# A hybrid decoder trunk in two passes: the second pass's input is loaded into a spare buffer and normalized beside the first pass's output

## The edit

A buffer XN is laid over the top of the overlaid region. After the fence that ends the first pass's feed-forward, SyncE loads the next pass's input into XN; the final norm and the stores follow as before; then squares, sums and norm read XN and write H, and GpSimd copies XN into X. The load and norm at the head of the second pass are gone.

```diff
+    off[0] = max(endA, endB, endF) - 8 * TP * 4
+    assert off[0] >= region + 42496
+    XN = alloc("XN", [128, 8, TP], F32)
...
-    def rms_rstd(ct):
+    def rms_rstd(ct, src=None, sname="X"):
+        src = X if src is None else src
...
-    def norm_chunk(ct, sec_scale, sec_shift, ch, rsk):
+    def norm_chunk(ct, sec_scale, sec_shift, ch, rsk, src=None, sname="X"):
...
-    def norm_to_H(ct, sec_scale, sec_shift, pre=None):
+    def norm_to_H(ct, sec_scale, sec_shift, pre=None, src=None, sname="X"):
...
     for p in range(NPASS):
         tiles = pass_tiles(p)
         last = p == NPASS - 1
-        if p > 0:
-            load_x(p)
-        if p > 0:
-            for ct in tiles:
-                norm_to_H(ct, 1, 0)
...
         P.fence()
+        if not last:
+            for ch in range(8):
+                P.dma("sp", XN[:, ch, :], dram["xT"][:, ch, (p + 1) * TP:(p + 2) * TP], writes=[("XN", ch, 0), ("XN", ch, 1)])
         for ct in tiles:
             rs, rk = rms_rstd(ct)
...
         if p == 0:
             P.dma("pool", dram["yT"][:, :, T:T + NS * TS], X[:, :, TP:TP + NS * TS], reads=[("X", ch, 2) for ch in range(8)])
+        if not last:
+            for ct in pass_tiles(p + 1):
+                norm_to_H(ct, 1, 0, src=XN, sname="XN")
+            for ch in range(8):
+                P.op("pool", lambda e, ch=ch: e.tensor_copy(out=X[:, ch, 0:TP], in_=XN[:, ch, :]), reads=[("XN", ch, 0), ("XN", ch, 1)], writes=[("X", ch, 0), ("X", ch, 1)])
```

More of the change, by code:

```diff
@@ L510, in rms_rstd @@
             sq = SQ[:, ch % 2, 0:ct.cn]
-            P.op("act", lambda e, ch=ch, sq=sq: e.activation(out=sq, in_=ct.flat2(X, ch), func=AF.Square), reads=[("X", ch, ct.idx)], writes=[("SQ", ch % 2)])
+            P.op("act", lambda e, ch=ch, sq=sq: e.activation(out=sq, in_=ct.flat2(src, ch), func=AF.Square), reads=[(sname, ch, ct.idx)], writes=[("SQ", ch % 2)])
             P.op("pe", lambda e, ch=ch, sq=sq: e.matmul(PSB[b][:, 0:ct.cn], lhsT=ONES, rhs=sq, start=(ch == 0), stop=(ch == 7)),
@@ L518, in rms_rstd @@
         return rs, rk
-    def norm_chunk(ct, sec_scale, sec_shift, ch, rsk):
+    def norm_chunk(ct, sec_scale, sec_shift, ch, rsk, src=None, sname="X"):
+        src = X if src is None else src
         rs, rk = rsk
         tb, tk = nexttb()
-        P.op("dve", lambda e: e.tensor_tensor(out=ct.tmp(tb), in0=ct.flat(X, ch), in1=ct.tmp(rs), op=ALU.mult),
-             reads=[("X", ch, ct.idx), rk], writes=[tk])
+        P.op("dve", lambda e: e.tensor_tensor(out=ct.tmp(tb), in0=ct.flat(src, ch), in1=ct.tmp(rs), op=ALU.mult),
+             reads=[(sname, ch, ct.idx), rk], writes=[tk])
         affine(ct, ct.flat(H, ch), ct.tmp(tb), sec_scale, sec_shift, ch, [tk], [("H", ch, ct.idx)])
-    def norm_to_H(ct, sec_scale, sec_shift, pre=None):
-        rsk = pre if pre is not None else rms_rstd(ct)
+    def norm_to_H(ct, sec_scale, sec_shift, pre=None, src=None, sname="X"):
+        rsk = pre if pre is not None else rms_rstd(ct, src, sname)
         for ch in range(8):
-            norm_chunk(ct, sec_scale, sec_shift, ch, rsk)
+            norm_chunk(ct, sec_scale, sec_shift, ch, rsk, src, sname)
     hr = lambda k, ct: ct.flat2(H, k)
```

## What the kernel has to compute

```python
mod = silu(c) @ w_ada + b_ada          # shift1, scale1, gate1, shift2, scale2, gate2
h = rmsnorm(x, g_norm1) * (1 + scale1) + shift1
z = h @ w_in                           # conv branch, recurrent branch, two merge gates
...                                    # 31-tap conv + layernorm + silu; 4-tap conv + gated scan
x = x + gate1 * (merged @ w_out)
h = rmsnorm(x, g_norm2) * (1 + scale2) + shift2
up = causal_dwconv3(h @ w_up)          # split into g, v
x = x + gate2 * ((gelu(g) * v) @ w_down)
y = rmsnorm(x, g_final)
```

## Where the time went without the edit

| | |
|---|---|
| time, median of 2 runs (range) | 2128.13 us (2126.47 to 2129.79) |
| the profiled execution: time, span | 2121.32 us, 2119.7 us |
| busy PE, DVE, ACT, POOL | 80%, 43%, 49%, 5% |
| TensorE's mean granted clock, cores 0 to 3 and 4 to 7 | 0.894 to 0.895, 0.900 to 0.902 of full speed |
| chain that ended last, by engine | PE 71%, DVE 14%, ACT 6%, issue 4%, DMA 4% |
| X<-xT loads | 17 issues, 512 KB each, 12.9 us to landing (median) |
| yT<-X stores | 17 issues, 512 KB each, 7.4 us to landing (median) |
| POOL copy of 128x352 f32 (L559) | 482 ns |
| granted clock, window 1130 to 1140 us, and 1195 to 1215 us | 0.50, 0.91 |

### Profiler output for the unedited kernel

How to read it: one execution, slowest core, us unless ns; L and a number is a source line. 1 busy time by engine, 2 the same in 40 slices (tenths; PEclk the granted TensorE clock), 3 DMA queues, 4 the chain that set the end, 5 groups by cost and what they waited for, 6 DMA issues and landing times.

```text
span 2119.5 us, 28040 instructions; the slowest of 8 cores (2104.0 to 2119.7 us)
## 1 busy us (share of the span) xinstructions
PE 1703.6 (80%) x8804; PEld 784.7 (37%) x8804; DVE 901.0 (43%) x1426; ACT 1032.1 (49%) x1578; POOL 96.3 (5%) x437
## 2 busy tenths in 40 slices
PE   2589795996369789999993789969844979999993
PEld 0245442443124344445441234424311423444441
DVE  0532113458843534443353433234496342433444
ACT  4533347468643444445543421273775445555542
POOL 2020000000000000000001000000000000000000
PEclk9999997998579789999995799979986988999996
DMA  6734332442124323333235320034312542334433
GB/s 211 213 120 138 119 91 59 120 118 58 41 80 125 92 70 114 106 100 107 84 99 155 113 89 1 4 87 129 107 54 63 140 119 76 119 120 119 118 92 119
DMA packets 71280, 216.77 MB, mean 102 GB/s; under 512 B 7856, under 2 KB 14016, under 8 KB 70752
## 3 DMA queue, kind: packets, MB, share of 16 engines
q1 hardware_dynamic: 67856, 199.26, 32.4%
q0 software_dynamic: 3280, 15.72, 2.1%
HBM read 202.76 MB, written 12.19 MB: 101 GB/s over the span
## 4 chain that ended last, share of the span: by engine, by line
PE 71%; DVE 14%; ACT 6%; issue 4%; DMA 4%; DVEq 0%; SPq 0%; POOL 0%; ACTq 0%; POOLq 0%
PE psb L414 47%; PE psb L591 11%; PE psb L852 6%; PE psb L430 3%; DVE BT L736 2%; DVE GT L524 2%; DVE GT L674 1%; DMA yT<-X 1%; DMA X<-xT 1%; DVE H L492 1%; DVE BT L723 1%; DMA WS<-w_ada 1%; DVE BT L724 1%; PE psb L512 1%; ACT SQ L511 1%
## 5 line engine op out<-in xcount | busy, mean ns | idle before, releaser
L414 PE MATMUL psb<-H,WB 128*128 128x512 bf16 (+1 forms) x4000 | 785.0, 356 | 46.0 <-DVE H L492 18.0
L414 PEld LDWEIGHTS psb<-H,WB 128*128 128x128 bf16 x4000 | 365.8, 99 | 455.9 <-issue 105.6
L385 ACT ACTIVATE WB<-WS 128x1024 bf16<-128x1024 f32 (+3 forms) x448 | 391.4, 890 | 179.0 <-PE psb L414 125.1
L591 PE MATMUL psb<-UC,DG 128*128 128x512 bf16 (+1 forms) x1240 | 242.2, 355 | 23.9 <-DVE DG L585 23.9
L504 DVE SCALAR_TENSOR_TENSOR X<-psb,MOD,X 128x512 f32<-128x512 f32 x224 | 166.1, 750 | 126.9 <-PE psb L414 110.7
L818 ACT ACTIVATE UPB<-psb 128x512 bf16<-128x512 f32 (+1 forms) x240 | 123.4, 533 | 190.4 <-PE psb L414 190.4
L857 DVE SCALAR_TENSOR_TENSOR GV<-psb,PV,FT 128x512 bf16<-128x512 f32 (+1 forms) x120 | 78.1, 669 | 311.8 <-PE psb L852 272.1
L414 PE MATMUL psb<-GV,WB 128*128 128x512 bf16 (+1 forms) x960 | 184.7, 355 | 0.0
L591 PEld LDWEIGHTS psb<-UC,DG 128*128 128x128 bf16 x1240 | 113.2, 98 | 144.2 <-issue 34.0
L852 PE MATMUL psb<-UPB,DG 128*128 128x512 bf16 (+1 forms) x720 | 141.6, 348 | 19.8 <-DVE DG L842 19.8
L512 PE MATMUL psb<-SQ,ONES 128*128 128x512 bf16 (+1 forms) x120 | 55.4, 490 | 100.3 <-ACT SQ L511 99.2
(11 more groups left out here) (117 smaller groups left out, 1293.7 us busy)
## 6 DMA issues: line engine op xcount, KB each, us to landing
WS<-w_in SPq DMA_DIRECT2D x104, 512.0 KB, 4.2
WS<-w_up SPq DMA_DIRECT2D x96, 512.0 KB, 4.4
WS<-w_ada SPq DMA_DIRECT2D x48, 512.0 KB, 4.6
WS<-w_dn SPq DMA_DIRECT2D x96, 256.0 KB, 2.8
WS<-w_ro SPq DMA_DIRECT2D x32, 320.0 KB, 4.9
X<-xT SPq DMA_DIRECT2D x17, 512.0 KB, 12.9
yT<-X POOLq DMA_DIRECT2D x17, 512.0 KB, 7.4
WS<-w_co SPq DMA_DIRECT2D x16, 512.0 KB, 4.4
```

The lines of the kernel that those rows point to most:

```text
L385: P.op("act", lambda e, ss=ss, sb=sb, kc=kc: e.activation(out=WB[:, sb, 0:kc * 128], in_=WS[:, ss, 0:kc * 128], func=AF.Copy), reads=[("ws ...
L414: P.op("pe", lambda e, b=b, k=k, ct=ct, w=w: e.matmul(PSB[b][:, 0:ct.cn], lhsT=w[:, k, :], rhs=rhs_fn(k, ct), start=(k == 0), stop=(k == k ...
L591: P.op("pe", lambda e, ch=ch, j=j, dsl=dsl, ct=ct, b=b: e.matmul(PSB[b][:, 0:ct.cn], lhsT=DG[:, dsl, j, :], rhs=ct.halo_r(UC, ch, 30, j), ...
```

## Expected

Between the passes TensorE waits for final scaling, the store's release of X, and the new input's load, squares and norm. 2128 - 25 (norm ending earlier) + 1 (copies) = 2104 us, range 2094 to 2114.

## On the chip

New time over old: 0.9891, so faster.

| | before | after |
|---|---|---|
| time, median | 2124.88 us (10 runs) | 2102.98 us (11 runs) |
| ratio, 95% interval | | 0.9891 (0.9872 to 0.9911) |
| profiled execution: time, span | 2121.32, 2119.7 us | 2105.55, 2103.8 us |
| span, median of cores 4 to 7 of that execution | 2104.3 us | 2082.0 us |
| chain that ended last: PE, DMA | 71%, 4% | 72%, 2% |

The kernel is faster by 1.1%, some 23 us (19 to 27), so the change stays within 2%. In some executions of every kernel the cores of one die have a lower granted clock and take longer: the ratio leaves those executions out and the medians do not, and stretches within an execution are compared on cores without it.

The account below looks back on a forecast made before the run.

Parts of the forecast that it names:

- The load lies in the spare buffer ahead of its first reader: At the pass boundary: load released at the fence, about 1119, 4.2 MB at 314 GB/s in some 13 us, there by about 1134.
- The store leaves the path: Between the passes: the wait for the result's store to let go of buffer X, 17.74 us in the chain, goes.
- The factors for the norm come at 1148.8, 25.5 us earlier: After the final norm's exponential at 1140.94: each tile's squares, sums and root take 7.8 us, factors ready about 1148.8 and 1156.6.
- VectorE needs the same 20.2 us to norm sixteen chunks: Second pass's first norm: VectorE takes 20.2 us as before and ends at about 1169, 25 us earlier.
- The copies cost 1 us, through the small halo copies behind them: Eight GpSimd copies into X, 1.4 us each, delay halo copies and VectorE's first UC write to about 1170; 1 us off the gain.
- The other side: At the boundary: large copies and VectorE's norm each take twice their length, projections wait past 1194, kernel ends at about 2135 us.

## Looking back

### Why the prediction was right

It named 2104 us, 24 less than the 2128 of the first two runs; measured were 2102.98 us, and 23 us less by the ratio 0.9891. The main cause, in one sentence: the next input is now loaded while the final norm runs and the transfer engines had been all but idle (2 and 16 GB/s), and not behind it beside the store, so the run of waits between the passes, from the final norm's first square to the start of the projections (the boundary), fell from 75.7 to 54.9 us on the profiled core. The mechanism was right. That the number came within about 1 us is in part luck: the first two runs lay 3 us above the median of all ten, 2124.88 us, and against that median the gain was 21.9 us and not 24; the boundary gave 20.8 us on that core and 19 to 22 on the eight.

- *The load lies in the spare buffer ahead of its first reader.* Right, with less room than said. Predicted was 13 us of transfer at 314 GB/s; the windows show 186 and then 303 GB/s in the two stretches of 10 us around and behind the fence, weight loads included, and the last chunk landed about 1140, some 18 us after the first was issued at 1121.8. The first square that reads it started at 1143.75, with no wait for it.
- *The store leaves the path.* Right, and the runs say how much belongs to what. With the kernel before and no first-pass store the boundary took 61 us in the mean, 14 less. With the spare buffer, but the load issued only behind the final scaling, it took 71.1 us in the mean (68.1 to 74.1), 4 less, and the whole kernel 0.9974 of before (0.9962 to 0.9987), some 5 us less: the load then needs no release of X, but runs side by side with the store at 311 to 344 GB/s, and the squares go at that pace. The early start, which keeps load and store apart in time, carries the gain; the spare buffer is what allows it.
- *The factors for the norm come at 1148.8, 25.5 us earlier.* Right: the first norm operation started 30.1 us behind the first square, and 55.4 before, 25.2 less.
- *VectorE needs the same 20.2 us to norm sixteen chunks.* This term was mis-sized: it took 24.6 us, 1151.88 to 1176.5. The first two operations took 4.33 and 1.29 us in place of 0.69 and 0.55, held up by the copies that the change adds. With the copies moved into the projections both were back at 0.69 and 0.55 us and the boundary took 50.2 to 50.5 us in two runs.
- *The copies cost 1 us, through the small halo copies behind them.* The wrong path, and a price some 3 us too low. The prediction charged 1 us because GpSimd's halo copies queue behind the eight large ones and VectorE's first write of the conv input UC waits for them. They ended at 1159.8, and that write came at 1182.9: 23 us to spare, since one copy took 1.0 to 1.1 us and not 1.4, and the store, alone on the transfer engines from 1145 on, let the last copy go at 1156.3. The prediction had the hold of VectorE and GpSimd in its sentence on the other side, from the 4.13 us of a copy beside a VectorE operation, but charged nothing for it in the sum.
- *The other side: the copies and the norm hold each other at twice their length, 2135 us.* It needed the copies to hold up the whole norm. They were under way for 3.2 us when the norm began and over after its first chunk, so the hold was bounded by what was left of eight copies. With sixteen copies in place of eight the boundary rose to 59.3 to 62.9 us, still far below 75.7.

The Trainium skill, on its page "SBUF — State Buffer", section "SBUF: two separate sides", calls the port pair of VectorE and GpSimd an exclusive lock: the one that starts first has it for a whole instruction, and the other blocks. The traces agree in that VectorE waits and doesn't slow down in proportion (one operation of 0.69 us took 4.33 us). They differ in how long: with the copies doubled, one operation was held through the rest of the row of sixteen on four of the eight cores, 13.1 to 13.2 us in all, where a lock given back after each instruction would have let it in after one. On the other four cores the turns from the second operation on fit the page.

The boundary fell by less than the 25.2 us by which the factors come earlier, and by as much as the copies' hold explains: 25.2 - 4.4 = 20.8 us, as measured on that core.

### What to carry to other kernels

When a buffer is reused for "store the old, load the new", ask first when the transfer engines stand idle, and start the load there; a second buffer whose load starts beside the store gains little (some 5 of 23 us here), since both share about one rate. A copy on an idle engine is not free: GpSimd's SBUF copies held VectorE up for 4 us in the one place where VectorE ended the path; moved into the projections, one behind each chunk, they cost under 1 us. Measure such a stretch from a landmark of its own to the next; that was good to half a microsecond where whole times scattered by several.

### What the runs showed of the hardware

- A two-input f32 VectorE operation (0.69 us alone) beside GpSimd copies of 128x1024 f32 (1.04 us alone) took between 1.4 and 5.3 us as the first of the norm on the eight cores of one execution of the changed kernel, and 13.1 to 13.2 us beside sixteen copies on four cores. On the other four it took 2.4 to 3.4 us, and then the engines took turns, mostly at 1.51 us for each such operation; the one-input operation between them took 1.07 us in place of 0.55. Which of the two comes about isn't explained here; the first copy started 3.2 us ahead of the operation on either kind of core.
- The reverse hold shows with the eight copies moved into the projections: the last of them took 5.10 us where the others took 1.04, beside VectorE's one operation of 4.2 us that builds the convolution's diagonal weights.
- Load and store side by side moved 311 to 344 GB/s on a core with all eight cores at it (the spare buffer with the late load); the load, with only weight loads behind it, moved 286 and 303 GB/s in stretches that it filled in the changed kernel. So the two share about one rate. The stretch from 1140 to 1150 of the changed kernel, in which the store follows the early load, moved 373 GB/s.
